# Load order, head-output copies, halved projection steps and a second bank for key transposes in a fused encoder step

### Which function is being tuned?

```python
qa,ka,va,qb,kb,vb = split(rmsnorm(x) @ w_in)          # rope on qa,ka,qb,kb
oa = swa(qa, ka, va, sink)                            # 8 heads, window: own and 2 earlier chunks of 64
p  = softmax(qb_c @ kb_c) for c in 0,1                # 4 "differential" heads, chunk-causal
ob = rmsnorm((p0 - lam*p1) @ vb, g_subln) * 0.8
h  = x + concat(oa, ob) @ w_out
h  = h + softmax((rmsnorm(h) @ w_xq) @ mk) @ mv @ w_xo  # mk,mv = rmsnorm(mem) @ w_xkv for the prompt
h  = h + relu(rmsnorm(h) @ w_up)**2 @ w_down
y  = rmsnorm(h, g_final)
```

### What does the change do?

It has these parts.

1. Start: SP loads unit 0 before tile 1 of x. POOL copies the old sample caches after the stores of the third unit, not first of all.
2. Head outputs: DVE does `out_dve(i-3)` ahead of `row_max(i, [0])`. For a differential head it is a plain copy of the bank to `ostage`, which waits for ACT's sum of squares (`s_osq`), no longer for `oscale`; a new operation `finish_head(i-3)`, behind `row_max(i, [0])`, multiplies `ostage` in place, and POOL's store waits for it (`s_ofin`).
3. A step with a single step of the input projection does four of its eight blocks of 128 before `values(i-2)` and four behind it.
4. In the last 24 steps, key transposes at an odd place of a step's list go to another bank: 3 in a `diffs` step, 1 or 0 (the one that the step's scores don't use) for query tiles below 4, else 7 as before. PE waits for the exponentials that read this bank; later scores on it wait for the eviction. Low-part evictions have a semaphore of their own, `s_preplo`.
5. The memory projection steps 93 to 96 move from attention steps 20, 21, 22, 23 of the last 24 to 21, 23 and two steps behind the last scores. What ACT and DVE do with them (`unit_begun`, `split_lo`) moves along.
6. Behind attention: PE transposes `mix_d` tile 0 without a wait for the last evictions, and waits ahead of tile 1. The transposes of `turn` use the banks 4 to 7 in rotated order. SP loads `mix_d` tiles 0 and 1 first, then `h` in three groups of three with two `mix_d` tiles behind each of the first two, and the gain last. `mix8` lies elsewhere in SBUF.

```diff
+for _i in range(I_D2, I_X):
+    _kind, _x, _t = STEPS[_i]
+    _free = 3 if _kind == "diffs" else 1 - _i % 2 if _t < 4 else 7
+    PREP[_i] = [(what, _free if n % 2 and what[0] in ("kc_diff", "mem") else bank) for n, (what, bank) in enumerate(PREP[_i])]
-KV_BESIDE = [I_D2 + _i for _i in (5, 7, 8, 9, 10, 12, 13, 14, 16, 17, 18, 19, 20, 21, 22, 23)]
+KV_BESIDE = [I_D2 + _i for _i in (5, 7, 8, 9, 10, 12, 13, 14, 16, 17, 18, 19, 21, 23, 24, 25)]
...
+        def prepared_on(i, j):
+            on = [n for n, (m, _, b) in enumerate(PREP_LIST) if I_D2 <= m < i < I_X and b in score_banks(i, j)]
+            last = [[n for n in on if (PREP_LIST[n][1][0] == "mem") == low][-1:] for low in (False, True)]
+            return [prepared(n) for ns in last for n in ns]
...   SP, start
             load_gain("g_attn")
+            load_unit(0)
             load_tile(1, x_tile(1))
-            load_unit(0)
...   SP, behind attention
+            sp.wait_ge(s_prep, PREP_NO[("head", 15)] + 1)
+            load_mix(0)
+            load_mix(1)
             sp.wait_ge(s_gemm, Q_OUT)
             for t in range(3):
                 sp.dma_start(h[:, t, :], x_tile(t)).then_inc(s_h, 16)
+            load_mix(2)
+            load_mix(3)
+            sp.wait_ge(s_sc, H_AT[I_X])
+            for t in range(3, 6):
+                sp.dma_start(h[:, t, :], x_tile(t)).then_inc(s_h_mid, 16)
+            load_mix(4)
+            load_mix(5)
             sp.wait_ge(s_mix8d, 16 * 9)
+            for t in range(6, TT):
+                sp.dma_start(h[:, t, :], x_tile(t)).then_inc(s_h_late, 16)
+            for t in range(6, TT):
+                load_mix(t)
             load_gain("g_cross")
...   DVE
                 elif kind == "diff":
-                    dve.wait_ge(s_oscale, DIFF_NO[i] + 1)
-                    last = V.scalar_tensor_tensor(ostage[:, slot_of(i), 0:P], bank[:, 0:P], oscale[:, i % 4:i % 4 + 1],
-                                                  subln[:, :], ALU.mult, ALU.mult)
+                    dve.wait_ge(s_osq, DIFF_NO[i] + 1)
+                    last = V.tensor_copy(ostage[:, slot_of(i), 0:P], bank[:, 0:P])
...
+            def finish_head(i):
+                dve.wait_ge(s_out, i + 1)
+                dve.wait_ge(s_oscale, DIFF_NO[i] + 1)
+                o = ostage[:, slot_of(i), 0:P]
+                V.scalar_tensor_tensor(o, o, oscale[:, i % 4:i % 4 + 1], subln[:, :], ALU.mult, ALU.mult)\
+                    .then_inc(s_ofin, 1)
...
+                    if first <= i - 3 < end:
+                        out_dve(i - 3)
                     if ahead:
                         row_max(i, [0])
-                    if first <= i - 3 < end:
-                        out_dve(i - 3)
+                    if first <= i - 3 < end and STEPS[i - 3][0] == "diff":
+                        finish_head(i - 3)
...   PE
+                if f == F_MIX + 1:
+                    pe.wait_ge(s_evac, Q_OUT)
+                    pe.wait_ge(s_out, I_X)
...   prep
-                    pe.wait_ge(s_prepev, before + 1)
+                    pe.wait_ge(*prepared(before))
+                if b < 4 and PREP_LIST[n][0] in range(I_D2, I_X):
+                    pe.wait_ge(s_exp, halves_on(b, PREP_LIST[n][0]))
...   attention
+                    halved = len(beside) == 1 and beside[0] < Q_KV
...
+                    if halved:
+                        project_beside(beside[0], range(0, KD // 2))
+                    elif len(beside) > 1:
+                        project_beside(beside[0])
                     if first <= i - 2 < end:
                         values(i - 2)
...
+                    if halved:
+                        project_beside(beside[0], range(KD // 2, KD))
+                    elif len(beside) == 1:
+                        project_beside(beside[0])
```

More of the change, by code:

```diff
@@ L600, in scores_before, with prepared @@
                         if score_banks(m, k) & score_banks(i, j)), default=None)
+        def prepared(n):
+            low = [what[0] in ("head", "mem") for _, what, _ in PREP_LIST[:n + 1]]
+            return (s_preplo, sum(low)) if low[-1] else (s_prepev, n + 1 - sum(low))
         def halves_on(b, i):
@@ L810, in _ @@
             load_mix(1)
[L812 to L815, removed]
+            sp.wait_ge(s_gemm, Q_OUT)
+            for t in range(3):
+                sp.dma_start(h[:, t, :], x_tile(t)).then_inc(s_h, 16)
+            load_mix(2)
[5 more added lines that the diff above has]
+            load_mix(5)
+            sp.wait_ge(s_mix8d, 16 * 9)
+            for t in range(6, TT):
+                sp.dma_start(h[:, t, :], x_tile(t)).then_inc(s_h_late, 16)
+            for t in range(6, TT):
                 load_mix(t)
+            load_gain("g_cross")
             load_unit(U_XQ)
@@ L937, in _ @@
             pool.wait_ge(s_mhalf, 1)
-            for dst, src in ((sk_s, "cache_swa_k"), (sv_s, "cache_swa_v")):
-                old = a[src].rearrange("l b s h d -> (l b) s (h d)")
-                pool.dma_start(dst[:, 0:P - DECS, :], old[:, DECS:P, :]).then_inc(s_cache, 16)
             def rsqrt(f):
@@ L966, in _ @@
                 store(q)
+            for dst, src in ((sk_s, "cache_swa_k"), (sv_s, "cache_swa_v")):
+                old = a[src].rearrange("l b s h d -> (l b) s (h d)")
+                pool.dma_start(dst[:, 0:P - DECS, :], old[:, DECS:P, :]).then_inc(s_cache, 16)
             def rsqrt_mem():
@@ L1271, in attention @@
                             unit_begun(UNIT_AT[q])
-                    if i == I_KV_DONE:
+                    if first == 0 and i == I_KV_DONE:
                         unit_begun(U_OUT)
@@ L1837, in project @@
                 hi, lo = wview(w_hi, u), wview(w_lo, u)
-                for k in range(KD):
+                for k in blocks:
                     for n, (xt, w) in enumerate(((x_hi_t, hi), (x_hi_t, lo), (x_lo_t, hi))):
@@ L1841, in project, with project_beside @@
                                   start=(k == 0 and n == 0), stop=(k == KD - 1 and n == 2))
-                last.then_inc(s_gemm, 1)
-            def project_beside(q):
+                if KD - 1 in blocks:
+                    last.then_inc(s_gemm, 1)
+            def project_beside(q, blocks=range(KD)):
                 u = max(v for v in range(U_OUT) if first_step(v) <= q)
@@ L1849, in project_beside @@
                 t = q - first_step(u)
-                if q >= Q_BESIDE:
+                if q >= Q_BESIDE and 0 in blocks:
                     before = beside_before_on_bank(q)
@@ L2019, in scores @@
                             pe.wait_ge(s_exp, before)
+                        for done in prepared_on(i, j):
+                            pe.wait_ge(*done)
                         if beside_on(i, j) is not None:
@@ L2193, in attention @@
                             prep(PREP_NO[what])
[L2194 to L2195 removed]
+                    if halved:
+                        project_beside(beside[0], range(KD // 2, KD))
+                    elif len(beside) == 1:
+                        project_beside(beside[0])
+                    else:
+                        for q in beside[1:2]:
+                            project_beside(q)
                     if first <= i - 1 < end:
```

64 lines of the change are left out of this document (28 added, 36 removed).

### Where does the old version spend its time?

How to read it: one execution, slowest core, us unless ns; L and a number is a source line. 1 busy time by engine, 2 the same in 40 slices (tenths; PEclk the granted TensorE clock), 3 DMA queues, 4 the chain that set the end, 5 groups by cost and what they waited for, 6 DMA issues and landing times.

```text
span 1914.5 us, 29333 instructions
## 1 busy us (share of the span) xinstructions
PE 1764.4 (92%) x11905; PEld 1629.2 (85%) x11905; DVE 872.8 (46%) x1651; ACT 547.5 (29%) x1192; POOL 172.0 (9%) x355
## 2 busy tenths in 40 slices
PE   5998988887787589999999999999999999999998
PEld 5997887775666589998879999999999999999997
DVE  4556554555435332522432454444444444444445
ACT  4213343366443321302540231111111111111112
POOL 2113321011111200110000000000000000000001
PEclk9999999999999799999999999999999999999999
DMA  6312321143543530534625111111101111111102
GB/s 214 113 44 62 104 77 63 61 147 114 180 160 126 187 132 23 195 125 158 231 71 180 45 45 45 45 44 44 43 31 36 44 44 44 44 44 44 55 0 99
DMA packets 107482, 170.39 MB, mean 89 GB/s; under 512 B 7496, under 2 KB 75720, under 8 KB 107368
## 3 DMA queue, kind: packets, MB, share of 16 engines
q1 hardware_dynamic: 79464, 126.78, 19.4%
q0 software_dynamic: 8160, 22.29, 3.4%
q10 hardware_dynamic: 19760, 19.92, 3.2%
HBM read 138.17 MB, written 31.72 MB: 89 GB/s over the span
## 4 chain that ended last, share of the span: by engine, by line
PE 84%; DVE 5%; DMA 4%; ACT 3%; issue 3%; POOL 1%; SPq 0%; ACTq 0%; DVEq 0%; POOLq 0%
PE banks L1886 26%; PE banks L1840 24%; PE banks L2255 21%; PE banks L2128 2%; PE banks L1973 2%; PE banks L1828 1%; DMA w_raw<-in_cache_mem_k 1%; PE banks L2096 1%; DVE w_lo L1384 1%; PE banks L2148 1%; PE banks L2028 1%; PE banks L2117 1%; PE banks L2056 1%; ACT probs L1213 1%; DMA scaled<-mix_d 1%
## 5 line engine op out<-in xcount | busy, mean ns | idle before, releaser
L1840 PE MATMUL banks<-w_hi,xt_hi 128*128 128x256 f32 x1224 | 355.9, 291 | 9.4 <-DVE stage L1434 2.7
L1840 PE MATMUL banks<-w_lo,xt_hi 128*128 128x256 f32 x1224 | 346.4, 283 | 0.0
L1840 PE MATMUL banks<-w_hi,xt_lo 128*128 128x256 f32 x1224 | 345.6, 282 | 0.0
L1886 PE MATMUL banks<-xt_hi,w_hi 128*128 128x384 f32 x960 | 323.0, 336 | 0.0
L1886 PE MATMUL banks<-xt_hi,w_lo 128*128 128x384 f32 x960 | 322.7, 336 | 0.0
L1886 PE MATMUL banks<-xt_lo,w_hi 128*128 128x384 f32 x960 | 322.6, 336 | 0.0
L1840 PEld LDWEIGHTS banks<-w_hi,xt_hi 128*128 128x128 f32 x1224 | 235.1, 192 | 14.8 <-issue 6.2
L1768 DVE TENSOR_TENSOR h<-h,banks 128x512 f32<-128x512 f32 x288 | 192.2, 685 | 98.7 <-PE banks L2255 96.7
L1047 ACT ACTIVATE w_hi<-w_raw 128x2048 fp32r<-128x2048 f32 x61 | 116.8, 1915 | 419.4 <-PE banks L2255 225.8
L1840 PEld LDWEIGHTS banks<-w_lo,xt_hi 128*128 128x128 f32 x1224 | 235.2, 192 | 0.0
L1840 PEld LDWEIGHTS banks<-w_hi,xt_lo 128*128 128x128 f32 x1224 | 234.7, 192 | 0.0
(11 more groups left out here) (216 smaller groups left out, 2225.6 us busy)
## 6 DMA issues: line engine op xcount, KB each, us to landing
w_raw<-in_w_up SPq DMA_DIRECT2D x16, 1024.0 KB, 5.3
w_raw<-in_w_down SPq DMA_DIRECT2D x16, 1024.0 KB, 4.8
w_raw<-in_w_xkv ACTq DMA_DIRECT2D x8, 1024.0 KB, 7.4
kc_diff<-in_cache_diff_k SPq DMA_DIRECT2D x16, 512.0 KB, 3.9
vc_diff<-in_cache_diff_v SPq DMA_DIRECT2D x8, 1024.0 KB, 5.7
w_raw<-in_cache_mem_k SPq DMA_DIRECT2D x16, 512.0 KB, 7.7
w_raw<-in_w_in ACTq DMA_DIRECT2D x7, 1024.0 KB, 5.4
scaled<-mix_d SPq DMA_DIRECT2D x9, 512.0 KB, 3.5
```

The lines of the kernel that those rows point to most:

```text
L1840: last = mm(out, xt[:, k, tok:tok + P], w[:, k, :], start=(k == 0 and n == 0), stop=(k == KD - 1 and n == 2))
L1886: last = mm(out, w[:, k, :], xt[:, k, tok:tok + CH], start=(k == 0 and n == 0), stop=(k == KD - 1 and n == 2))
```

### How fast was the old version?

| what | value |
|---|---|
| median of 3 runs | 1914.48 us (1914.31 to 1918.17) |
| the profiled execution: its own time | 1916.34 us |
| its span from first to last instruction | 1914.5 us |
| mean granted TensorE clock | 0.977 of full |
| PE busy | 1764.4 us, 92% of the span |
| PEld, DVE, ACT, POOL busy | 85%, 46%, 29%, 9% |

### Faster or slower?

The edit saved 1.7% of the run time.

The changed kernel took 1881.8 us (median of 4 runs, 1878.1 to 1882.7), the kernel before beside it 1914.4 (4 runs, 1910.5 to 1918.2): ratio 0.9826, 95% interval 0.9802 to 0.985. In five further rounds it was 1880.3 (1878.8 to 1882.7), ratio 0.9807, interval 0.978 to 0.9833. So the two sets of rounds say 33 and 37 us faster, with intervals that reach from 29 to 42. The forecast was 40 (1874 us), and both medians lie in its range. The profiled executions are 38.3 apart: 1878.05 with a span of 1876.2, against 1916.34 with 1914.5.

What follows compares the result with a forecast made beforehand. PE was nearly always busy from 700 us on; before that, idle waits and the 1.2 GHz clock cost time. Terms 1 + 2.5 + 13 + 9 + 14 = 39.5, with 0.5 more 40, gave 1874 us; range 1861 to 1893.

Steps and rivals of the forecast that it cites:

- Start: Before PE's first product: loading unit 0 earlier and moving the copies gains 1 us; bounds 1.3 later to 2.0 sooner.
- Heads 0 and 1: Differential heads 0 and 1: values no longer wait for the output eviction, exponentials limit the gain; 2.5 us, bounds 0 to 5.6.
- Band: Steps with one projection step: half a projection fills the hole before values; 13 us with regained clock, bounds 7 to 16.
- The clock "above 0.95": Sign that the forecast is right: in the band the granted clock is above 0.95, from a mean of 0.91 before.
- Heads 2 and 3 to step 19: Last 24 attention steps up to step 19: second bank shortens projections' waits for key transpose evictions; 9 us, bounds 3 to 13.
- Steps 20 to 23 and the drain: End of attention to the output projection: shorter steps, earlier mix read-back; 14 us saved, 18 with high clock, 8 at worst.
- 0 to 2 lost: Drain: the first h group, issued only after projection 96, also gates tile 0's low part; 0 to 2 us lost.
- Rival A: Latency chain takes more: holes go but scores wait for exponentials; 22 us saved, 1892 us; chance 0.18.
- the sign of 10: Sign for the latency chain taking more: PE's waits for exponentials at scores above 10 us.
- B: Full clock: drain keeps 2.4 GHz, band and second half reach their bounds; 51 us saved, 1863 us; chance 0.13.
- C: DVE's order decides every step, halves and banks only shift PE's wait; only a reduced drain gain, about 1908 us; chance 0.03.
- D: Slower: idle spots of about 4 us ahead of 36 output projections keep the clock low; up to 1953 us; chance 0.04.

Runs made afterwards that it cites:

- the splits moved: Changed kernel with memory projections in steps 20 to 23 and copies in front, plus output projection's first two weight splits and streams' squares and scalings moved from between last heads: 1866.3 us.

### Why was the prediction right, and where it wasn't?

**Start**: forecast 1, bound 2.0, measured 2.7. What failed is "if the four loads keep their total and only the copies go". The total didn't stay: the copies had taken half of the transfer engines' time from 4 to 8 us, and without them tile 1 was there at 11.30 (forecast 13.5), and the split began at 12.36 (forecast 14.8, before 15.08). The Trainium skill (DMA: Bandwidth & Descriptors, "Two DMAs through the same engine are not ordered") says that nothing orders transfers across the 16 engines, and from it I had read that the swap would give 0; with the copies in front this agrees, 22.94 against 22.27. The Trainium skill (DMA: Bandwidth & Descriptors, "Queues, rings and completion order") also says that a transfer engine takes turns between the queues that have work. The shares of 57% and 54% from 4 to 8 us fit it, and I should have weighed it; the lower total from 8 to 12 us it doesn't explain.

**Heads 0 and 1**: 2.5 forecast, 3.7 measured. Step (0, 7) goes as written: values without a wait, and then the next scores stand for the exponential:

```profile
184.28 0.55 PE L2069 MATMUL banks<-heads_a 64*128 64x128 f32 x6 [0.84 <-ACT probs L1236]
```

Which part gives it is open: from q 27 to q 61 the change saves 4.0, without the halves 3.0 and without the earlier copy 3.8, so neither alone carries it.

**Band**: 13 forecast, 14.9 measured. The mechanism, the place and the split into holes and clock hold: 10.1 us less idle (10 forecast), the other 4.8 with 14.6 us less at 1.2 GHz (4 forecast). The clock "above 0.95" is met in these steps (0.98), not in the whole stretch up to 422 (0.95). In the sample steps the two score groups are 4.54 us apart (forecast 4.6):

```profile
314.92 0.39 PE L2085 MATMUL banks<-ktc_swa,zs 128*128 128x128 f32 x2
...
319.46 0.39 PE L2085 MATMUL banks<-ktc_swa,zs 128*128 128x128 f32 x2
```

**Heads 2 and 3 to step 19**: 9 forecast, 10.3 measured; right in the net, wrong in its parts. Waits of projections for `ktc_diff` were to fall below 3 and are at 6.9; the second bank takes away 7.2 only against what it would be with the other edits in place. The clock, taken as 1, is mis-sized: without the bank alone it costs 7.2. Sample scores that wait for a key eviction (L2090) are at 3.1 us, 1.8 more than before, where 1.5 was taken. The 1 us for the earlier copy isn't there.

**Steps 20 to 23 and the drain** is the term that failed: 14 forecast (13.8 by its parts), 8.5 measured, the low end that I gave "if DVE's order bites once more". Most of its parts came as written: scores(21) 2.4 sooner (2.6), scores(22) 3.9 in all (4.0), step 22 gives 1.3 back (1.7), 4.24 before `values(23)` (4.3), one hole of 3.9 before the second `mix_d` transposes (4), and the last memory projection ends 21.9 us behind `turn_probs(22)` (21.7). Two parts were mis-sized, and they make up the difference.

The first is the clock in step 23. At the end of `turn_probs(22)` 3.5 us are gained and not 5.2, since the scores and the key transposes behind them run at the low clock and take 4.0 us in place of 2.2. PE had stood 2.6 us ahead of `values(21)`, and from there on its matmuls are slow (10 of them in 2.47, before in 1.35). Before, and in the changed kernel:

```profile
626.23 1.65 PE L2028 MATMUL banks<-heads_g 64*128 64x512 f32 x12
627.81 0.66 PE L1973 MATMUL banks<-ident,gain 128*128 128x128 f32 x4
```

```profile
591.98 2.93 PE L2069 MATMUL banks<-heads_g 64*128 64x512 f32 x12 [1.09 <-ACT probs L1236]
594.84 1.11 PE L2012 MATMUL banks<-ident,gain 128*128 128x128 f32 x4
```

The second is `h`. I wrote "0 to 2 lost" and put nothing into the sum; DVE stood 3.4 for it, and tile 0 of the output projection starts 31.6 us behind `turn_probs(22)` in place of 27.8:

```profile
631.23 2.48 DVE L1420 TENSOR_TENSOR xt_lo<-banks,xt_hi 128x512 fp32r<-128x512 f32 x4 [3.40 <-DMA h<-in_x_prompt]
```

Beyond the sizes, the move of the memory projections was the wrong thing to do. The prediction saw what arrives in the drain, two projections of 2.9 and 4.7 us and the splits; but it never set this against the 5.2 that leave the steps, with the projections' old places beside the new. The experiment does, and the move costs 8 to 12 us. What saves time in the drain is the read-back ahead of `h` (16 by its own experiment, with the late projections in place).

**The end**, 0 in the forecast, is -4.2. It was not among the parts that I looked at: I took the copies' new place as free because POOL is idle there.

**The sum.** Before step 20 the forecast had 25.5 and 31.6 came; from there to tile 2 it had 14 and 8.5 came. So 39.5 against 40.1 at that mark is luck in part: two errors that cancel. At the end of the span it is 38.3 between the profiled executions, and 33 and 37 by the runs. Rival A showed in one new row (4.3 us of scores waiting for exponentials; with the band's 6.6, of which 6.0 were there before, 10.9, so by its letter the sign of 10 is reached, but only 4.9 of it is new); B in none beyond the band, since q 92 to 99 ran at a clock of 0.79; C is refuted by the halves' and the banks' experiments, 12 us each; D by the clock of 1.00 from 660 on.

The best of the kernels run is the changed one with the memory projections back in steps 20 to 23, with or without the copies in front (both 0.9743, 49 us faster than before, 12 more than the change itself; the 0.9734 with the splits moved is not apart from it).

### What carries over to other kernels?

Work that is moved off a tight step is costed where it lands as much as where it leaves, and the two are set side by side: list what is released only when it is done (a load, a weight split, a buffer), and see who is next in the chain there. Filling the time in which PE waits with half of a unit of work that is there anyway gave the hole and the clock behind it, 15 us in the band. A gain of a second bank is to be measured with the other edits in place, and with the clock: the waits of the kernel before gave 7.4 for it, and 12.5 came.

### What did the runs show that I had not expected?

**The end of the span.** Copies ahead of the first norm: 3.1 us from DVE's last scaling to the end (all six profiles of such kernels). Copies behind the first projections, at 117 us: 7.3 (all eight). In the changed kernel nothing moves in the last 4.2 us:

```profile
1868.96:1872.00 3.04, 0.00 (x0) 0.00 (x0) 0.00 (x0) 0.00 (x0) 0.00 (x0) 0.50 0.62 251
1872.00:1876.20 4.20, 0.00 (x0) 0.00 (x0) 0.00 (x0) 0.00 (x0) 0.00 (x0) 0.50 0.00 0
```

With the copies in front, transfers go on at 246 GB/s on average up to the end. The instruction records of the traces, which the views leave out, show who is late: each engine closes the program with a drain, and POOL's lasts 9.5 us in all eight, in place of 4.7 or 4.8 in all six, while SP's is over 4.4 us before the end. That the place of the copies decides it is shown; why POOL's drain takes longer for it is open.

**Scatter.** Two profiles of one kernel can differ by 3 to 4 us at a mark in attention, and by how much of a stretch ran at 1.2 GHz: from q 74 to 81 it was 16.0 and 23.1 us in two profiles of the changed kernel, though the stretch was only 1.2 us longer (114.4 and 115.6). A difference of under 3 us between two variants here is not settled by one profile.
